# Four gate-of-attention tiles moved beside the tiles over past tokens, and a first tile that runs with the contraction outermost

## The diff under test

Seven parts change together.

1. The four light tiles az go from the own stage to places beside past tiles. Their buffer isn't free there, so each result is stored in DRAM (az_kept) and read back in one load in the own stage.
2. The own stage has four light tiles (aq) in place of eight; the steps of the mLSTM stand one light tile apart, and those of the 16-token stream stand within the first band tile.
3. The first heavy tile has k outermost and the three regions within. Its results lie in other PSUM banks.
4. The gates are fp32 products of the raw x with the 8 gate columns, scaled by the norm's gain and padded to 32, and go to four groups of 32 columns (five blocks of tokens per k), two k at a time, in place of two fp32r products of 16 columns per region.
5. x comes in nine parts over k (k 0, k 1, then pairs), each with two loads (384 and 656 tokens), not region after region.
6. Each half tile of weights, each part of x and each part of the tokens is one gapless block in DRAM.
7. ScalarE's and GpSimd's early order changes: squares of tokens and splitting of weights trade places; the warm-up products are 12, 6 and 8 in place of 16 and 4.

```diff
+OWN_MID = [("aq", i) for i in range(4)]
 WITH_BAND = [(n, i) for i in range(4) for n in ("ak", "av")]
 OWN_LAST = [("sz", i) for i in range(4)]
 OUT = [("out", i) for i in range(KT)]
 BESIDE = {("su", 3): (("mq", 0), ("mq", 1)), ("mk", 0): (("mq", 2), ("mo", 0)), ("mv", 0): (("mq", 3), ("mo", 1))}
-BESIDE.update(zip(WITH_PAST[6:], [(t,) for t in (("mo", 2), ("mo", 3), ("mz", 0), ("mz", 1), ("mz", 2), ("mz", 3))]))
+BESIDE.update(zip(WITH_PAST[6:], [(("mo", 2), ("mo", 3)), (("mz", 0),), (("mz", 1), ("mz", 2)), (("mz", 3), ("az", 0)), (("az", 1),), (("az", 2), ("az", 3))]))
 BESIDE.update(zip(WITH_BAND, [((a, i), (b, i)) for i in range(4) for a, b in (("cc", "cb"), ("cx", "cz"))]))
 
 
...
-WARM_UP, STAY_WARM = 16, 4
-
-X_PARTS = (8, 4, 4)
+WARM_UP = (12, 6, 8)
+
+X_PARTS = [range(0, 1), range(1, 2)] + [range(k, k + 2) for k in range(2, KT, 2)]
+PART_OF = [n for n, ks in enumerate(X_PARTS) for _ in ks]
+
+
+GATE_COLS = 256 + DT
+SPLIT_AT = (0, REGIONS[1][0], NT)
+GATE_BLOCKS = [(0, 0, 256), (1, 256, 384), (2, 512, 768), (3, 768, NT), (1, 384, 512)]
 
 OUT_ROWS = tuple(range(4, 16)) + tuple(range(0, 4))
...
     with top:
@@ -198,16 +206,22 @@
         X01 = X[:, 0:2, :].rearrange("p a n -> p (a n)")
 
         RB = [X[:, 2, 0:sizes[0]], X[:, 3, 0:sizes[1]], X[:, 4, 0:sizes[2]]]
-        GX = [X[0:16, 4, 0:sizes[0]], X[0:16, 3, 0:sizes[1]], X[0:16, 1, 0:sizes[2]]]
+        GX = X[:, 4, 0:GATE_COLS]
 
 
 
         AREA = [0]
...
-                sp.dma_start(raw(half), w_all[AT[tile], :, 8 * kh:8 * kh + 8, :]).then_inc(wraw[SLOT[q]], 16)
-
-            def load_x(r, parts):
-                size = KT // X_PARTS[r]
+                sp.dma_start(raw(half), w_all[AT[tile], kh]).then_inc(wraw[SLOT[q]], 16)
+
+            def load_x(parts):
+
                 for n in parts:
-                    here = slice(size * n, size * n + size)
-                    sp.dma_start(xraw[r][:, here], x_past[r][:, here, :]).then_inc(x_in[r][n], 16)
+                    ks = X_PARTS[n]
+                    for r in range(2):
+                        sp.dma_start(split[r][1][:, ks.start:ks.stop], x_past[r][ks.start // 2, :, ks.start % 2:ks.start % 2 + len(ks)]).then_inc(x_in[n], 16)
...
-                if here == ("az", 0, 1):
+                if here == ("aq", 3, 1):
...
+                    sp.wait_ge(az_out, 64)
+                    sp.dma_start(u_mid[:, 4:8, :], az_kept).then_inc(ct_in, 16)
...
-            g.tensor_copy(gx[:, :, 0:8], gw[:, :, :]).then_inc(gx_done, 1)
+            pool.wait_ge(g_in_done, 16)
             pool.wait_ge(gx_done, 1)
-            g.tensor_tensor(gx[:, :, 8:16], gw[:, :, :], gx[:, :, 0:8].bitcast(F), SUB).then_inc(gx_done, 1)
+            g.tensor_tensor(gx[:, :, 0:8], gw[:, :, :], gcol[:, :].unsqueeze(2).broadcast_to([128, KT, 8]), MUL).then_inc(gx_done, 1)
...
             def first_heavy():
 
+                def warm(n):
+                    for _ in range(n):
+                        mm(X[:, 0, 0:128], ident[:, :], ident[:, :], start=True, stop=True)
+
+                warm(WARM_UP[0])
                 pe.wait_ge(gx_done, 2)
-                for r in range(3):
-                    for k in range(KT):
-
-                        if (r, k) == (0, 4):
-                            for _ in range(STAY_WARM):
-                                mm(X[:, 0, 0:128], ident[:, :], ident[:, :], start=True, stop=True)
-                        pe.wait_ge(x_low, KT * r + k + 1)
-                        gate_products(r, k)
-                        kh = k // 8
-                        if (r, k) == (0, 0):
-                            pe.wait_ge(lo_early, 1)
-                        if r == 0 and k in (4, 8):
-                            pe.wait_ge(*low_ready(HEAVY[0], kh))
-                        last = three_products(G[:, r, 0:sizes[r]], kh, r, k)
-                        if (r, k) == (2, 7):
-                            last.then_inc(heavy_first, 1)
-                    last.then_inc(bank_full, 1)
+                gate_products(0)
+                warm(WARM_UP[1])
+                gate_products(1)
+                warm(WARM_UP[2])
+                pe.wait_ge(lo_early, 1)
+                for k in range(KT):
+                    kh = k // 8
+                    if k % 2 and k + 1 < KT:
+                        gate_products(k + 1)
+                        gate_products(k + 2)
+                    if k in (4, 8):
+                        pe.wait_ge(*low_ready(HEAVY[0], kh))
+                    for r in range(3):
+                        if r < 2:
+                            pe.wait_ge(x_low, 2 * k + r + 1)
+                        last = three_products(X[:, 1 + r, 0:sizes[r]], kh, r, k)
+                        if k == KT - 1:
+                            last.then_inc(bank_full, 1)
+                    if k == 7:
+                        last.then_inc(heavy_first, 1)
...
-            def gate_products(r, k):
-                for n, part in enumerate((xhi, xlo)):
-                    last = mm(GX[r], gx[:, k], part[r][:, k], start=(k == 0 and n == 0), stop=(k == KT - 1 and n == 1))
-                if k == KT - 1:
-                    last.then_inc(gate_mm, 1)
+            def gate_products(k):
+
+                pe.wait_ge(x_in[PART_OF[k]], 32)
+                for n, (j, t0, t1) in enumerate(GATE_BLOCKS):
+                    r, at = int(t0 >= SPLIT_AT[1]), t0 - 256 * j
+                    last = mm(GX[32 * j:32 * j + 32, at:at + t1 - t0], gx[:, k], split[r][1][:, k, t0 - SPLIT_AT[r]:t1 - SPLIT_AT[r]],
+                              start=(k == 0 and n < 4), stop=(k == KT - 1), skip_group_check=True)
+                last.then_inc(gate_read, 1)
 
             def gate_turn():
...
-            for _ in range(WARM_UP):
-                mm(X[:, 0, 0:128], ident[:, :], ident[:, :], start=True, stop=True)
             first_heavy()
             for n, tile in enumerate(WITH_PAST):
                 name, i = tile
                 if n:
                     heavy_half(tile, 0)
-                    if n == 2:
-                        spread_roots()
-                    if 1 <= n <= 4:
-                        (gate_turn, gate_rows, gate_ends, gate_columns)[n - 1]()
-                    heavy_half(tile, 1)
+                    if n in (1, 4):
+                        {1: gate_turn, 4: gate_columns}[n]()
+                    heavy_half(tile, 1, {2: (lambda: None, roots_and_rows), 3: (lambda: None, gate_ends)}.get(n, ()))
                     if name == "mk" and i > 0:
                         past_state(i - 1)
                 lights(tile)
@@ -1045,34 +1078,34 @@
                     s5_kernels(n - 7)
             for n, tile in enumerate(OWN_MID):
                 light(tile)
+                if n == 0:
+                    past_state(3)
                 if n == 1:
-                    past_state(3)
-                if n == 2:
                     own_rows(0)
                     own_front(0)
-                if n == 4:
+                if n == 2:
                     own_back(0)
                     own_states(0)
-                if n == 5:
+                if n == 3:
                     own_turn(0)
-                if n == 6:
-                    own_rows(1)
-                    own_front(1)
-                if n == 7:
-                    own_back(1)
             for tile in WITH_BAND:
                 name, i = tile
                 heavy_half(tile, 0)
                 if tile == ("ak", 0):
-                    own_states(1)
-                    own_turn(1)
+                    own_rows(1)
+                    own_front(1)
                 if name == "av":
                     s5_inputs(i)
                 heavy_half(tile, 1)
                 if name == "ak" and i > 0:
                     s5_outputs(i - 1)
                 first, second = BESIDE[tile]
+                if tile == ("ak", 0):
+                    own_back(1)
                 light(first)
+                if tile == ("ak", 0):
+                    own_states(1)
+                    own_turn(1)
                 light(second)
...
+                if name == "az":
+                    if tile[1]:
+                        act.wait_ge(az_out, 16 * tile[1])
+                    fn(az_here[:, :], G[:, FIRST_SEGMENT[tile] % 3, 0:width], func).then_inc(evac_done, 1)
+                    act.wait_ge(evac_done, FIRST_SEGMENT[tile] + 1)
+                    act.dma_start(az_kept[:, tile[1], :], az_here[:, :]).then_inc(az_out, 16)
+                    return
...
-            high_x(1, range(KT))
-            high_x(2, range(KT))
+            high_x(range(8, KT))
+            high_w(HEAVY[1], 0)
...
+                if after and n:
+                    high_w(after, 0)
                 if n == 1:
-                    squares(range(8, 13))
+                    squares(range(8, 9))
                     fn(dec[:, 0:1], eps[:, 0:1], ACT.Sqrt)
-                if after:
-                    high_w(after, 0)
...
+                dve.wait_ge(gate_read, k + 1)
```

(96 more changed lines are left out.)

103 lines of the change are left out of this document (47 added, 56 removed).

## The program it belongs to

```python
def _layer(x, att_cache, ml_state, conv_buf, s5_state, p):
    h = _rmsnorm(x, g)
    (aq, ak, av, az, mq, mk, mv, mo, mz, mif, cb, cc, cx, cz, su, sz) = _split(h @ w_in)
    ...
    ya, new_k, new_v = _band_attention_prompt(aq, ak, av, rel_bias)
    gates = mif.astype(jnp.float32) + b_if.astype(jnp.float32)
    ym, (C_new, n_new, m_new) = _mlstm(heads(mq, ML_HEADS), heads(mk, ML_HEADS), heads(mv, ML_HEADS),
                                      gates[..., :ML_HEADS], jax.nn.log_sigmoid(gates[..., ML_HEADS:]), ml_state)
    ym = jax.nn.sigmoid(mo.astype(jnp.float32)) * ym
    yc, conv_new = _short_conv(cb, cc, cx, conv_buf, conv_w)
    ys, s5_re, s5_im = _s5(su, ...)
    branches = ((ya, az), (ym, mz), (yc, cz), (ys, sz))
    y = jnp.concatenate([silu(z) * yb for yb, z in branches], axis=-1)
    x = x + (y @ w_out)
```

## Baseline

| | |
|---|---|
| time, median of 3 runs | 719.22 us (717.3 to 736.59) |
| the profiled execution | 717.36 us, span of its slowest core 715.4 us |
| spans of the cores | 712.1 to 715.4 us, granted clock 0.996 to 0.998 |
| TensorE busy | 699.7 us, 98% |
| VectorE, ScalarE, GpSimd busy | 358.6, 195.1, 166.7 us |
| TensorE idle, by what ended it | heavy products on GpSimd's low weights 2.6 us in 2 waits, longest 1.8; the first warm-up on the identity 2.1; gate products on VectorE's low x 1.9; a light tile on its weights 1.2; output squares 0.5 |
| TensorE busy in 0:10, 10:20, then each 10 us to 70, 70:80 | 7.18, 8.77, five times 10.00 to 70, 8.19 us |
| DMA share in the same slices | 0.75, 0.99, 1.00, 0.98, 1.00, 0.98, 1.00, 0.52 |
| DMA rate in the same slices | 159, 305, 327, 298, 324, 299, 261, 165 GB/s |
| TensorE busy in 350:400 and 400:450 | 48.75 and 49.21 us of 50 |
| the last 16 us (700:716) | TensorE busy 7.61 us |

### Profiler output for the unedited kernel

One profiled execution on the slowest core, in us unless ns is written; L12 is line 12 of the kernel. 1 busy time (PEld: TensorE's weight loads), 2 busy tenths in 40 slices (PEclk: granted clock), 3 DMA queues, 4 the chain that ended last, 5 costly groups with the idle time before them and its releaser, 6 DMA issues.

```text
span 715.4 us, 12525 instructions; the slowest of 8 cores (712.1 to 715.4 us)
## 1 busy us (share of the span) xinstructions
PE 699.7 (98%) x5267; PEld 676.6 (95%) x5267; DVE 358.6 (50%) x844; ACT 195.1 (27%) x351; POOL 166.7 (23%) x154
## 2 busy tenths in 40 slices
PE   7999899999999999999999999999999999999995
PEld 6889899999999999999998899999999999999995
DVE  4730393018598899998043254346137334333312
ACT  5776632114211211101002311122122112543223
POOL 1000462222213413222010231363162424000011
PEclk9999999999999999999999999999999999999999
DMA  8999622434525255474079944776775597998461
GB/s 232 310 301 291 197 94 86 148 91 119 129 91 189 60 190 116 165 204 132 22 207 284 278 144 162 200 199 180 250 211 168 183 270 209 316 323 310 125 206 66
DMA packets 49531, 133.38 MB, mean 186 GB/s; under 512 B 9220, under 2 KB 18052, under 8 KB 48932
## 3 DMA queue, kind: packets, MB, share of 16 engines
q1 hardware_dynamic: 37108, 112.63, 53.5%
q10 hardware_dynamic: 12368, 19.96, 8.2%
HBM read 118.95 MB, written 15.66 MB: 188 GB/s over the span
## 4 chain that ended last, share of the span: by engine, by line
PE 85%; DMA 7%; SPq 4%; ACT 1%; POOL 1%; issue 1%; DVE 0%; DVEq 0%; ACTq 0%
PE G L710 20%; PE G L727 16%; PE G L729 16%; PE G L728 16%; PE G L1102 8%; DMA u_first<-x_tok 3%; DMA wr<-w_all 2%; SPq L498 2%; DMA xt<-x_tok 2%; SPq L490 1%; PE X L912 1%; PE X L822 1%; PE G L1117 1%; PE X L974 1%; SPq L484 1%; POOL wparts L628 1%
## 5 line engine op out<-in xcount | busy, mean ns | idle before, releaser
L727 PE MATMUL G<-xhi,wparts 128*128 128x400 f32 (+2 forms) x832 | 267.5, 321 | 2.6 <-POOL wparts L628 2.6
L729 PE MATMUL G<-xhi,wparts 128*128 128x400 f32 (+2 forms) x832 | 264.8, 318 | 0.0
L728 PE MATMUL G<-xlo,wparts 128*128 128x400 f32 (+2 forms) x832 | 264.7, 318 | 0.0
L727 PEld LDWEIGHTS G<-xhi,wparts 128*128 128x128 f32 x832 | 156.6, 188 | 8.3 <-POOL wparts L628 3.2
L728 PEld LDWEIGHTS G<-xlo,wparts 128*128 128x128 f32 x832 | 156.5, 188 | 0.0
L729 PEld LDWEIGHTS G<-xhi,wparts 128*128 128x128 f32 x832 | 156.4, 188 | 0.0
L710 PE MATMUL G<-xs,wr 128*128 128x144 f32 (+1 forms) x976 | 123.4, 285 | 1.2 <-DMA wr<-w_all 1.2
L710 PEld LDWEIGHTS G<-xs,wr 128*128 128x128 f32 x976 | 121.5, 189 | 1.5 <-DMA wr<-w_all 1.4
L628 POOL TENSOR_TENSOR wparts<-wr,wparts 128x1024 fp32r<-128x1024 f32 x29 | 70.7, 2437 | 218.7 <-ACT wparts L1192 218.7
L1192 ACT ACTIVATE wparts<-wr 128x1024 fp32r<-128x1024 f32 x32 | 33.8, 1055 | 91.7 <-PE G L729 85.6
L1941 DVE STREAM_TRANSPOSE VT<-Vt 32x256 f32<-32x256 f32 x64 | 27.9, 436 | 44.5 <-DMA Vt<-s_inputs 43.6
(11 more groups left out here) (401 smaller groups left out, 802.2 us busy)
## 6 DMA issues: line engine op xcount, KB each, us to landing
wr<-w_all SPq DMA_DIRECT2D x107, 512.0 KB, 7.8
w_mid<-w_all SPq DMA_DIRECT2D x28, 512.0 KB, 6.3
w_late<-w_all SPq DMA_DIRECT2D x16, 512.0 KB, 10.9
xt<-x_tok SPq DMA_DIRECT2D x9, 512.0 KB, 11.4
xraw<-x SPq DMA_DIRECT2D x4, 800.0 KB, 21.3
xraw<-x SPq DMA_DIRECT2D x8, 384.0 KB, 9.7
xs<-x_tok SPq DMA_DIRECT2D x5, 512.0 KB, 12.4
abias<-bias_p ACTq DMA_DIRECT2D x4, 640.0 KB, 11.5
```

The lines of the kernel that those rows point to most:

```text
L727: mm(o, whi[:, kh, k % 8], xhi[r][:, k], start=(k == 0), stop=False)
L728: mm(o, whi[:, kh, k % 8], xlo[r][:, k], start=False, stop=False)
L729: return mm(o, wlo[:, kh, k % 8], xhi[r][:, k], start=False, stop=(k == KT - 1))
```

## Forecast, written ahead of the run

TensorE was taken to bound the kernel nearly everywhere, 699.7 us busy of 715.4. First tile 5.5 us, less 1 for the su 2 wait, plus 1.5 for the own stage: 6 us, 713.2; predicted 713.0 us, range 706.5 to 718.5.

## On the chip

The edit cost 2.2% of the run time.

| | before | after |
|---|---|---|
| time, median | 736.59 us (717.3 to 738.13, 5 executions) | 734.16 us (733.44 to 735.52, 5 executions) |
| ratio after / before on record | | 1.0217, 95% interval 1.0153 to 1.0281 |
| the profiled execution | 717.36 us | 733.44 us |
| spans of its cores | 712.1 to 715.4 us | 708.7 to 712.3 us on cores 0, 1, 4, 5; 729.8 to 731.4 us on 2, 3, 6, 7 |
| TensorE busy, slowest core | 699.7 us | 717.9 us |

The ratio can't be understood without one sentence more: it sets executions of the kernel before in which no core's clock was held down (717.3 and 719.22 us) against executions of the changed kernel in which four cores' clocks were (733.44 and 734.29 us), while the medians of all five differ by 2.4 us the other way.

A forecast was written before the change was run, and what follows sets the result against it.

The forecast's parts named there:

- gates that don't overlap: First tile: 32-column groups don't overlap with 256-column blocks; gates take 29 us in place of 15; slower by over 2%: 0.03.
- The gates: First tile's gates in four 32-column groups: 0.63 us per k, 10.1 us in all, 5 us less than before.
- The first tile: First heavy tile: the last x lets it end no sooner than 44 to 45 us, against some 50; 5.5 us won.
- The wait given back at the third heavy tile (su 2): Second half of su 2, split at 79.63 us behind the last squares, reached some 6 us sooner: about 1 us lost.
- The own stage: Moving az off this stage saves no product and wins back only its waits; 1.5 us counted.
- two waits: TensorE's waits in the own stage: 1.2 us for weights and 0.8 for GpSimd's low parts.

The follow-up runs named there:

- run 0: Not a run's label: the words "in another run 0 and 1 alone" mean cores 0 and 1 in another run, which the text doesn't identify.

## Review

### Why the prediction was wrong

**The main cause of the measured outcome is TensorE's clock, not work or waits.** In the profiled execution of 733.44 us, cores 2, 3, 6 and 7 run from about 387 to 547 us at 0.81 of the full clock and take 729.8 to 731.4 us; cores 0, 1, 4 and 5 run the same program at 0.994 to 0.998 and take 708.7 to 712.3 us. Within the stretch the heavy tiles' 400-column products start 205 ns apart in place of 183, and a light tile takes 4.90 us in place of 4.09. From these, 160 us at 0.81 lose an estimated 17 us if all were heavy products and 26 us if all were light ones; these cores end some 20 us behind the others. The prediction (713 us, with a range of 706.5 to 718.5) took every duration from cores at full clock and had no term for a slower one: that is the step that failed. One of the three executions of the kernel before that it started from, at 736.59 us, already lay 17 us above the next one. Its only way to a slower time, gates that don't overlap (729 us), did not happen.

**The kernel before is struck too.** Its executions come at 717, at 737 and at 757 us, the same steps of 20 us: 3 of 5 were above 730 us when the two kernels were first timed, then 3 of 33 on one chip and 6 of 11 on another. Where each core's clock is on record, the cores 20 us behind show a mean of 0.951 to 0.964, like those of the changed kernel; no trace shows their stretch.

The TensorE page of the Trainium skill ("TensorE: Matmul & The Clock Gate", the note on the peak-current limiter in Part 1) has a limit at 13/16 of the clock, 0.81; it has it take a whole die once three of its cores run dense products, and hold while the load lasts. In the profiled execution the clock fell to the same 0.81, but on one pair of cores of each die (2 and 3, 6 and 7; in another run 0 and 1 alone) while the other pair stayed at 1.00, and it came back after 160 us with TensorE busy. The measurement decides; whether it is the same limit no run shows.

**Whether the change makes the stretch more frequent is open.** The changed kernel was struck in 5 of 5 executions at first, in 6 of 13 on the one chip and in 5 of 6 on the other, more than the kernel before each time. Its idle stretch before ak 0 isn't needed for it: with that stretch filled by products 8 of 8 executions were struck on the second chip, without it by an early load again 8 of 8, and in different runs the 0.81 begins near 124, 279, 387, 400 or 447 us, three of them before ak 0. On the first chip, though, neither the kernel with the early load nor the one with the old own stage was struck in 4 executions each. Which part of the change, if any, raises the share wasn't isolated.

**The gates: right. The first tile: right in its number, not in its reason.** Forecast were 0.63 us per k for gates in four groups of 32 columns, read from other 32-column products of the kernel before. The trace has 0.59 us for one k and 1.05 for two. The first tile was to end at 44 to 45 us, 5.5 us sooner, held there by the arrival and splitting of the last x. On core 1 the next tile begins at 43.88 us in place of 49.51, 5.6 us sooner; but TensorE is busy for 34.94 of the 35 us from 10 to 45 us there and shows no wait for x, so its own products set the end. That the two limits lie close together is luck. At the end of the past tiles that core was 5.7 us ahead. With the old own stage put back, everything else in the change brings the cores from a mean of 713.7 to 707.7 us and the time to 709.94 us, a ratio of 0.9890 (0.9876 to 0.9905): 6.0 us, where the forecast for these parts was 4.5.

**The wait given back at the third heavy tile (su 2): it didn't come.** The forecast was 1 us, since squares of tokens stand ahead of the weights of that tile's second half. On core 1 that half is split at 73.69 us, 4.5 us sooner than on the same core before (78.18), and TensorE shows no wait there.

**The own stage: wrong in sign.** This is the stage that lost the four light tiles az. The forecast was a gain of 1.5 us by getting rid of two waits. One of them, 1.2 us for weights, stood on one core of eight in the trace it was read from (0 to 0.5 us on the others); the other, for GpSimd's low part before the first band tile (ak 0), grew. Measured on undisturbed cores, the new own stage costs 3.6 us (711.3 against 707.7 us). TensorE reaches ak 0 at 394.0 us instead of 402.8 on core 1, 5.7 us of it by the lead from the first tile, most of the rest since steps of the mLSTM moved behind ak 0's start. But SyncE issues that tile's weights only behind the kept arrays, az and the state, and these wait until the last past tile's results have been used (from 375.38 us), with half as many light tiles left to cover the loads. The weights land at 393 us, ScalarE and GpSimd need 3.5 us more, and TensorE idles 2.3 to 3.4 us.

Three costs add up to about the 3.6 us, in the mean of eight cores. The wait before ak 0 is 2.8 us in place of 0.8. After it the clock of five cores falls to the lower level, 1.2 GHz, for a short stretch: from ak 0's start to s5's first input products it is 35.59 us on a core with that fall and 34.09 us on one without, so 1.5 us on five of eight. And TensorE waits 0.8 us more for ScalarE's copy of a past tile's result, at 271 or 302 us, where two light tiles now stand together; why it does wasn't followed. With only the first load of ak 0 moved ahead of the kept arrays the wait before ak 0 and the fall of the clock are gone, the cores average 707.7 us and the kernel takes 710.71 us. The prediction counted the waits of the slowest core and checked the mLSTM chain; it didn't follow the order of the loads into the shorter stage.

**In sum**, where no core is held down the change measures 0.9973 (0.9958 to 0.9987), 2 us of the 6 that were forecast: the parts outside the own stage give 6.0 us of span and the new own stage takes 3.6 back. Moving az beside past tiles is by itself worth nothing measurable, even with the early load (710.71 us, against 709.94 us with az left in place): it saves the 0.8 us before ak 0 and pays 0.8 us at 271 or 302 us.

### What to carry to other kernels

Before a difference of 2% is put down to a change, set the cores of one execution side by side: if cores of one program differ by 20 us, look at their granted clock by windows first. When a stage gets shorter, the next stage needs its loads sooner, but they aren't issued sooner by that; for each stage that a change shortens, follow the issue order of the first load behind it. Read a wait on all cores before it is counted as a gain. Products with few output columns, sent to four column groups in turn, took here about a third of the time that the same products would take at the pace of full-width ones, and the pace could be read ahead from such a group in the kernel before.

### What the runs showed of the hardware

- A stretch at 0.81 of the clock lasts about 160 us (387 to 547 us; some 124 to 282 us in another run), strikes cores in pairs and costs a core 20 us. In one execution (820.29 us) two cores have a mean clock of 0.814, so nearly from end to end, and take 107 us more than the undisturbed ones. On the first chip the kernel before had none in 30 of 33.
- At 0.81 of the clock fp32r products of 400 columns start 205 ns apart in place of 183 (12% more), and a light tile of fp32 products takes 4.90 us in place of 4.09 (20% longer).
- Idle times of 2.3 to 3.4 us on a busy TensorE were followed by a short stretch at 1.2 GHz on most cores but not on all: with the same wait of 2.6 us, core 6 had it and core 3 had not.
- Five fp32 gate blocks of 128 to 272 columns in four column groups take 0.53 to 0.59 us, 10 records. An estimate from the light products' 0.86 ns a record and column would be 1.79 us for these 1040 columns.
